# First block: context and latents share nine up products, and the context's mixer moves among the latents' down products

## The edit

The context's up groups 0 and 1 stay alone in the opening, and the latents' groups 0 and 1 follow them alone. Groups 2 to 10 are made for both at once: a `pair` tile holds both sides' 256 columns, and one matmul moves 512 of them, so nine groups of weights are loaded and split once instead of twice. For this the latents' norm, transposes and split come into the opening: `x` is loaded on ScalarE's queue after the context's shape, ScalarE normalizes both tiles inside the opening's stream, and TensorE transposes them in front of the opening's fourth piece pair. The modulation products that stood before the context's groups 4 to 9 stand before the first six groups of the new loop. Then come the context's down halves, then the latents' down halves; the context's norm, mixer products, gates, convolution, keys and states, which stood between the latents' up groups, are dealt out between the pieces of the latents' down products. The latents' hidden rows wait in float32 (in the place of `x`, which is loaded a second time later) and are split during the second down half of the context.

```diff
 PARTS = (10, 11, 12, 13, 16, 17)
...
@@ -270,28 +272,30 @@
         w = I["ffn_w_in"]
         wg, wu, wd = w[0, :, 0:FF], w[0, :, FF:2 * FF], I["ffn_w_out"][0]
         self.opening(wg, wu)
+        for g in range(2):
+            self.mod(MODS[4 + g], (1, None)[g])
+            if g == 0:
+                self.dealt.update({("up", "x", 0, 0): 2, ("up", "x", 0, 1): 5})
+            self.up("x", g, 2, wg, wu)
+            self.settle((6, None)[g])
+            if g == 0:
+                self.turn = 3
         for g in range(2, NG):
-            if 4 <= g < EARLY:
-                self.mod(MODS[g])
-            self.up("c", g, 2, wg, wu)
+            if g < 6:
+                self.mod(MODS[4 + g])
+            self.up("m", g, 4, wg, wu, (), PAIRED.get(g, {}))
             self.settle()
-        self.down("c", 0, 0, 2, wd, 0, 22, {0: (10, 0), 12: (10, 1)})
-        for i in range(2):
-            self.shape("sh0", i)
-        self.summed(10)
-        self.down("c", 0, 1, 2, wd, 0, 22, {0: (11, 0), 12: (11, 1)})
-        for g in range(NG):
-            if g == NG - 1:
-                self.mod_part(12, 0)
-            self.up("x", g, 2, wg, wu)
-            self.settle()
-            if g == 0:
-                self.summed(11)
-            self.beside(g)
-        self.down("x", 0, 0, 2, wd, 0, 22, {4: (12, 1), 16: (13, 0)})
-        self.summed(12)
-        self.widen((9,), "hidden", 2 * NG)
-        self.product(("dn", "x", 0, 1), 2, lambda: self.second_half(wd))
...
-    def beside(self, g):
-
-        w = self.I["w_in"]
-        if g == 2:
-            for i in (2, 3):
-                self.shape("sh1", i)
-        if g == 3:
+    def down_x(self, wd, b):
+
+        w, rows = self.I["w_in"], self.index.setdefault(("dn", "x", 0, 0), [])
+
+        def keyed(*keys):
+            for key, n in keys:
+                self.take(*key, bank=b[n])
+
+        def turned():
+            keyed((("sh1", 2, 0), 0), (("sh1", 2, 1), 1), (("sh1", 3, 0), 2), (("sh1", 3, 1), 3))
+
+        def values():
+            self.dealt.update({("v", "c", 0): b[0], ("v", "c", 1): b[1], ("gin", "c", 0): b[2]})
             self.product(("v", "c"), 2, lambda: self.cols(w, 512, 512))
             self.product(("gin", "c"), 1, lambda: self.cols(w, 1536, 128))
-        if g == 4:
+
+        def columns():
+            self.dealt.update({("u", "c", 0): b[3], ("u", "c", 1): b[0]})
             self.product(("u", "c"), 2, lambda: self.cols(w, 0, 512))
-            self.take("gi", "c")
-            self.take("gf", "c")
-        if g == 6:
-            self.take("TO", "c")
-            for i in (2, 3):
-                self.take("kt", i)
-        if g in (7, 8):
-            for d in DIRECTIONS:
-                for p in range(2):
-                    self.take("st", d, g - 7, p)
+            keyed((("gi", "c"), 1), (("gf", "c"), 2))
+
+        def rest():
+            keyed((("mod2", MODS[12], 0), 0), (("mod2", MODS[13], 0), 1), (("TO", "c"), 4), (("kt", 2), 5), (("kt", 3), 3))
+            for c in range(2):
+                keyed(*((("st", d, c, p), 2 + 2 * d + p) for d in DIRECTIONS for p in range(2)))
+
+        nested = {(0, 8): turned, (0, 12): values, (0, 16): columns, (1, 16): rest}
...
+                if (half, at) in nested:
+                    nested[half, at]()
...
@@ -1011,18 +1060,21 @@
         hi, lo = xT
         nf, per = width // 128, 512 // ntok
         wh, wl = self.split(q)
+        rows = lambda t, k: t[:, k, 0:ntok] if ntok < 512 else t[:, k, :, :]
         for f in range(nf):
             if s == 0 and f % per == 0:
                 self.bank(*key, f // per)
             b = self.t.bank[(*key, f // per)][0]
             o = m.psum[b][:, (f % per) * ntok:(f % per + 1) * ntok]
+            if ntok == 512:
+                o = o.rearrange("p (a n) -> p a n", a=2)
             for k in range(kk):
                 kc, c = s * kk + k, slice(k * width + f * 128, k * width + f * 128 + 128)
                 fin = s == nsub - 1 and k == kk - 1
-                self.mm(o, wh[:, c], hi[:, kc, 0:ntok], kc == 0 and f % per == 0, False)
-                ins = self.mm(o, wh[:, c], lo[:, kc, 0:ntok], False, fin and q in self.t.paired)
+                self.mm(o, wh[:, c], rows(hi, kc), kc == 0 and f % per == 0, False)
+                ins = self.mm(o, wh[:, c], rows(lo, kc), False, fin and q in self.t.paired)
                 if q not in self.t.paired:
-                    ins = self.mm(o, wl[:, c], hi[:, kc, 0:ntok], False, fin)
+                    ins = self.mm(o, wl[:, c], rows(hi, kc), False, fin)
                 if fin and (f % per == per - 1 or f == nf - 1):
                     ins.then_inc(m.full[b], 1)
...
@@ -1184,6 +1229,9 @@
         self.mod()
         for n, (g, kh) in enumerate(OPENING):
             e.wait_ge(m.xt_done, 4 if kh else 2)
+            if n == 3:
+                for i in range(2):
+                    self.shape_z(("sh0", i), i)
             for v in range(2):
                 self.sub_w(2 * n + v, ("up", "c", g), 2 * kh + v, cT, 256, 4, 2, 512)
                 if n == 0:
@@ -1192,15 +1240,24 @@
                     else:
                         self.settle()
 
-        def ahead_c(g):
-            if 4 <= g < EARLY:
+        for g in range(NG):
+            if g < 6:
                 self.mod()
-        self.hidden("c", cT, 2, ahead_c, lambda g: None, between={
-            4: lambda: self.shape_z(("sh0", 0), 0), 7: lambda: self.shape_z(("sh0", 1), 1), 12: lambda: self.summed(10)})
-        self.own(2, 0)
-        self.own(2, 1)
-        self.hidden("x", xT, 0, lambda g: None, self.beside, 6, {(1, 2 * NG - 6 + 4): lambda: self.shape_z(("sh1", 0), 0)},
-                    {12: lambda: self.summed(12)})
+            if g == 0:
+                self.own(2, 0)
+                self.own(2, 1)
+            if g < 2:
+                self.product_w(("up", "x", g), xT, 256, 4, 2, 512)
+            else:
+                self.product_w(("up", "m", g), m.pair, 512, 4, 2, 512)
+            self.settle()
+            if g in (8, 10):
+                self.summed(6 + g // 2)
+        self.hidden("c")
+        self.hidden("x", 6, {(0, 17): lambda: self.context_states(0), (0, 21): lambda: self.context_states(1),
+                             (1, 20): lambda: self.shape_z(("sh1", 0), 0)},
+                    {4: lambda: self.shape_z(("sh1", 2), 2), 5: lambda: self.shape_z(("sh1", 3), 3), 7: self.context_values,
+                     9: self.context_columns, 11: lambda: self.summed(12), 12: lambda: self.summed(13), 14: self.context_keys})
...
@@ -1834,43 +1910,77 @@
             self.modulated(2 + half)
             self.shift(("sh0", 2), half, 0, 1, m.cTh, 0)
             self.shifted(("sh0", 3), half, m.cTh, 1)
-        self.stream(8, between={5: lambda: self.hide("c", 0)})
+        e.dma_start(m.x[:, :, :], m.I["x"].rearrange("(t p) d -> p t d", p=128)).then_inc(m.ld_x, 16)
+        norm = lambda i: self.normalize(m.x[:, i, :], m.z[:, i, :], loaded=m.ld_x)
+        self.stream(8, between={
+            2: lambda: norm(0), 3: lambda: norm(1), 5: lambda: self.hide("c", 0), 6: lambda: self.shape(("sh0", 0), 0, 0, m.xTh),
+            7: lambda: self.shape(("sh0", 1), 0, 0, m.xTh)})
         self.hide("c", 1)
-        for g in range(2, NG):
+        self.hidden(0)
+        for g in range(NG):
             self.stream(4)
-            self.hide("c", g)
-            if g == 2:
-                e.dma_start(m.x[:, :, :], m.I["x"].rearrange("(t p) d -> p t d", p=128)).then_inc(m.ld_x, 16)
-            if g in (6, 7):
-                self.normalize(m.x[:, g - 6, :], m.z[:, g - 6, :], loaded=m.ld_x)
-        self.hidden("c", NG - 1)
-        st = [self.stat() for _ in range(2)]
+            if g < 2:
+                self.hide("x", g)
+            else:
+                self.hide_pair(g)
+            if g != 1:
+                self.hidden(max(g - 1, 1))
+        self.hidden(NG - 1)
+        st, nst = [self.stat() for _ in range(2)], [None] * 2
+
+        def weigh(half):
+            for i in range(2):
+                bank, _ = self.filled("dn", "c", 0, half, i)
+                self.square(st[i][:, half:half + 1], bank[:, :], 1.0 / 16)
+
...
-        for g in range(NG):
-            self.stream(4, between=beside.get(g, {}))
-            self.hide("x", g)
-            self.beside(g)
-        self.hidden("x", NG - 1)
...
+        def scaled(i):
+            self.npool += 1
+            e.wait_ge(m.pool_rstd, self.npool)
+            for half in range(2):
+                c = slice(half * 512, half * 512 + 512)
+                e.activation(m.zx[:, i, c], m.xc[:, i, c], ACT.Copy, scale=nst[i][:, 3:4]).then_inc(m.normed, 1)
...
+        def reload():
+            e.wait_ge(m.hid_done, 2 * NG - 4)
+            e.dma_start(m.x[:, :, :], m.I["x"].rearrange("(t p) d -> p t d", p=128)).then_inc(m.ld_x, 16)
...
+
         self.last(NG, [[("dn", "x", 0, half, i) for i in range(2)] for half in range(2)], 0.5, True,
```

(255 more changed lines are left out.)

128 lines of the change are left out of this document (64 added, 64 removed).

## The program it belongs to

```python
def swiglu(h, w_in, w_out):        # w_in: 1024 x 5632 (gate | up), w_out: 2816 x 1024
    ...
def first_block(...):
    xc = ctx
    for l in range(DEPTH):         # here DEPTH is 1
        mod = (silu(c) @ w_mod[l] + b_mod[l]).reshape(-1, N_MOD, D_MODEL)
        modc = (silu(c_ctx) @ w_mod[l] + b_mod[l]).reshape(1, N_MOD, D_MODEL)
        x = ada_out(x, swiglu(ada_in(x, mod, 0, norm_pre[l, 0]), ffn_w_in[l, 0], ffn_w_out[l, 0]), mod, 0, norm_post[l, 0], 0.5)
        xc = ada_out(xc, swiglu(ada_in(xc, modc, 0, norm_pre[l, 0]), ffn_w_in[l, 0], ffn_w_out[l, 0]), modc, 0, norm_post[l, 0], 0.5)
        p = ada_in(x, mod, 1, norm_pre[l, 1]) @ w_in[l]
        pc = ada_in(xc, modc, 1, norm_pre[l, 1]) @ w_in[l, :, :M_COLS]
        h_lat, h_ctx = mlstm_bidir(p[..., :M_COLS], pc[..., :M_COLS], ...)
        ...                        # mixer output, a second feed-forward of x
    return x
```

## Baseline

| what | value |
|---|---|
| time, median of 3 runs (lowest to highest) | 2011.34 us (2011.26 to 2012.22) |
| the profiled execution: its own time / its span | 2011.61 us / 2009.8 us |
| granted TensorE clock over the span | 1.000 |
| busy share: PE, PEld, DVE, ACT, POOL | 98%, 83%, 67%, 55%, 4% |
| DMA: bytes read, mean rate | 390.40 MB, 195 GB/s |
| landing of a 1024 KB weight load (median by tensor) | 5.0 to 5.9 us |
| first block, context's opening to the latents' last down product | about 28 to 476 us of the span |

### One profiled run, no edit

How to read it: one execution, slowest core, us unless ns; L and a number is a source line. 1 busy time by engine, 2 the same in 40 slices (tenths; PEclk the granted TensorE clock), 3 DMA queues, 4 the chain that set the end, 5 groups by cost and what they waited for, 6 DMA issues and landing times.

```text
span 2009.8 us, 27479 instructions
## 1 busy us (share of the span) xinstructions
PE 1973.6 (98%) x10814; PEld 1674.0 (83%) x10814; DVE 1346.3 (67%) x2184; ACT 1105.2 (55%) x1746; POOL 78.9 (4%) x147
## 2 busy tenths in 40 slices
PE   7999999999999999999999999999999999999998
PEld 4998899987878888888997788888888897778887
DVE  4457676675887556654688896655665587997653
ACT  4444465445674445554656756545654646766552
POOL 0000000001100000000100000000000100000000
PEclk9999999999999999999999999999999999999999
DMA  9797755675377656555643476555756544367551
GB/s 335 255 304 256 246 190 171 216 256 184 122 235 251 199 193 213 181 194 182 201 147 105 148 237 212 189 168 178 218 173 216 191 124 159 126 202 227 188 185 46
DMA packets 282175, 393.23 MB, mean 196 GB/s; under 512 B 9660, under 2 KB 175996, under 8 KB 282048
## 3 DMA queue, kind: packets, MB, share of 16 engines
q1 hardware_dynamic: 277616, 379.62, 57.7%
q0 software_dynamic: 3456, 9.37, 1.4%
q10 hardware_dynamic: 976, 2.49, 0.3%
HBM read 390.40 MB, written 1.05 MB: 195 GB/s over the span
## 4 chain that ended last, share of the span: by engine, by line
PE 81%; DVE 9%; ACT 5%; DMA 2%; issue 2%; SPq 0%; POOL 0%; DVEq 0%; POOLq 0%; ACTq 0%
PE bank L986 20%; PE bank L988 20%; PE bank L987 20%; PE bank L950 19%; DVE junk L2929 2%; DMA raw<-in_ffn_w_in 2%; DVE wlo L2202 2%; DVE wlo L2213 1%; PE bank L1127 1%; ACT whi L1573 1%; PE bank L1035 1%; ACT whi L1583 1%; ACT gate L2135 1%; DVE tm L3088 0%; SPq L735 0%
## 5 line engine op out<-in xcount | busy, mean ns | idle before, releaser
L2202 DVE TENSOR_TENSOR wlo<-raw,whi 128x1024 fp32r<-128x1024 f32 x358 | 433.3, 1224 | 272.6 <-ACT whi L1573 267.0
L1573 ACT ACTIVATE whi<-raw 128x1024 fp32r<-128x1024 f32 x360 | 375.6, 1055 | 373.2 <-PE bank L988 214.4
L986 PE MATMUL bank<-whi,xTh 128*128 128x512 f32 (+1 forms) x1344 | 529.3, 394 | 2.5 <-DVE xTl L2276 2.4
L988 PE MATMUL bank<-whi,xTl 128*128 128x512 f32 (+1 forms) x1344 | 520.8, 388 | 0.0
L987 PE MATMUL bank<-wlo,xTh 128*128 128x512 f32 (+1 forms) x1344 | 520.2, 387 | 0.0
L2213 DVE SCALAR_TENSOR_TENSOR wlo<-raw,cols,whi 128x512 fp32r<-128x512 f32 (+1 forms) x592 | 406.1, 737 | 150.6 <-ACT whi L1583 147.4
L1583 ACT ACTIVATE whi<-raw,cols 128x512 fp32r<-128x512 f32 (+1 forms) x592 | 380.8, 704 | 144.9 <-PE bank L988 110.2
L986 PEld LDWEIGHTS bank<-whi,xTh 128*128 128x128 f32 x1344 | 252.6, 188 | 55.8 <-DVE xTl L2276 3.2
L988 PEld LDWEIGHTS bank<-whi,xTl 128*128 128x128 f32 x1344 | 252.4, 188 | 52.4
L987 PEld LDWEIGHTS bank<-wlo,xTh 128*128 128x128 f32 x1344 | 252.8, 188 | 48.9 <-issue 0.5
L950 PE MATMUL bank<-xTh,whi 128*128 128x256 f32 x696 | 197.0, 285 | 0.0
(11 more groups left out here) (382 smaller groups left out, 2434.2 us busy)
## 6 DMA issues: line engine op xcount, KB each, us to landing
raw<-in_w_in SPq DMA_DIRECT2D x68, 1024.0 KB, 5.2
raw<-in_ffn_w_in SPq DMA_DIRECT2D x132, 512.0 KB, 5.7
raw<-in_ffn_w_gate SPq DMA_DIRECT2D x88, 512.0 KB, 4.1
raw<-in_ffn_w_up SPq DMA_DIRECT2D x88, 512.0 KB, 5.1
raw<-in_ffn_w_down SPq DMA_DIRECT2D x40, 1024.0 KB, 5.0
raw<-in_w_mod SPq DMA_DIRECT2D x36, 1024.0 KB, 5.7
raw<-in_ffn_w_out SPq DMA_DIRECT2D x30, 1024.0 KB, 5.9
raw<-in_w_out SPq DMA_DIRECT2D x12, 1024.0 KB, 5.0
```

The lines of the kernel that those rows point to most:

```text
L986: e.matmul(o, hi[:, kc, sl], wh[:, c], start=at == 0 and k == 0, stop=False)
L988: ins = e.matmul(o, lo[:, kc, sl], wh[:, c], start=False, stop=fin)
L1573: e.activation(wh, raw, ACT.Copy).then_inc(m.whi_done, 1)
L2202: e.tensor_tensor(wl, raw, wh.bitcast(F32), ALU.subtract).then_inc(m.wlo_done, 1)
```

## On the chip

Change in run time: +0.92%.

| | before | changed |
|---|---|---|
| median (lowest to highest) | 2011.3 us (2011.15 to 2012.22) | 2030.38 us (2028.64 to 2031.21) |
| ratio to before | | 1.0092, 95% interval 1.008 to 1.0105 |
| profiled execution: its own time / span | 2011.61 / 2009.8 us | 2028.64 / 2026.6 us |
| mean granted TensorE clock | 1.000 | 0.995 |
| DMA read | 390.40 MB | 372.57 MB |

The changed kernel is 19 us slower. It reads 18 MB less, and VectorE and ScalarE work 47 and 39 us less; none of that was on the path. The profiled execution is the fastest of its four; its span is 16.8 us longer, and all of that lies in the first block.

The account below looks back on a forecast made before the run. The prediction took TensorE to bound the first block: 2011.3 us, less 10 for wider matmuls, plus 11 for the opening, plus 4 for down-stage waits, about 2016 us, range 2006 to 2025; slower by over 0.2% had chance 0.53.

Parts of the forecast that it names:

- TensorE as the bound, and splits and loads without value: First block: TensorE's matmuls bound it from 45 us on; halved splitting and loading of nine groups buys nothing by itself.
- The saving of 10 us from wider matmuls: Nine shared up groups: 864 merged matmuls save 2 x 0.121 - 0.229 = 0.012 us each, about 10 us.
- the 304 matmuls that it took for 256 columns: First block before the change: 36.68 us for 304 matmuls of 256 columns, 0.121 us each.
- The opening, 11 us forecast: Opening: TensorE waits 8 us for x's load and two norms, 2 to 3 us more for the latents' split.
- The latents' down stage, 4 us of waits forecast with 10 as the worst: Latents' down stage: the context's norm, gates, convolution and states moved there bring 4 us of new waits, 0 to 10.

## Looking back

### Why 19 us were lost where 5 were forecast

**Main cause.** The kernel became 19 us slower because two pieces of work that used to run beside long TensorE streams now stand in front of TensorE. In the opening TensorE waits 10 us for the load, norm and split of the latents `x`. In the latents' down stage it waits 11.8 us for the context's gates. Behind both waits it runs for a while at 1.2 GHz instead of 2.4, which costs about 5 us more. The wider matmuls of the shared groups (up groups 2 to 10, one matmul of 512 columns in place of two of 256) give back 11 us. With the norm moved ahead the changed kernel took 2023.63 us, with two VectorE calls of the gate chain moved 2025.4, with both 2019.09, against 2030.38.

The sum over the stretch from 45 us to the transposes that close the latents' down stage (462.11 us before, 479.15 after), from the starts of TensorE's records; "idle" is what the timeline names as such:

| | before | changed | shared groups made of 256-column matmuls |
|---|---|---|---|
| matmuls of the up groups and of the context's u and gin products | 258.3 | 248.8 | 259.6 |
| all other TensorE work | 157.5 | 162.5 | 163.0 |
| idle | 1.1 | 22.7 | 24.4 |
| sum | 416.9 | 433.9 | 447.1 |

The saving is 259.6 - 248.8 = 10.8 us. Idle time adds 22.66 - 1.13 = 21.5 us. The rest, 259.6 - 258.3 = 1.3 us and 162.5 - 157.5 = 5.0 us, is 6.3 us. Most of it is the lower clock: the matmuls that started at 0.50 took 4.8 us more than the same shapes at 1.00, 2.6 us in the opening and 2.1 in the down stage. Two more modulation matmuls in this stretch take 0.5 us; about 1 us is put down to nothing here. Together -10.8 + 21.5 + 6.3 = 17.0 us, the whole shift of that point.

**TensorE as the bound, and splits and loads without value: right.** The forecast gave the halved loads and splits nothing, since TensorE had no idle time. In the shared groups it has none either (208.00 of 208.00 us). With each shared matmul made as two of 256 columns and the loads still halved, the kernel took 2041.39 us, 29.8 us more than before the change.

**The saving of 10 us from wider matmuls: right.** 0.120 us for 256 columns and 0.228 for 512 give 10 to 11 us over 864 pairs; undoing it alone cost 11.0 us. Two readings in the forecast are a little off and change nothing: its rounded figures give 0.013 us a pair and not 0.012, and of the 304 matmuls that it took for 256 columns 16 are the modulation's; the other 288 start 0.1205 us apart. The Trainium skill, "TensorE: Matmul & The Clock Gate", section "Back-to-back issue gap", puts the isolated gap of one matmul at full clock at N / 2.4 ns + 2.5 ns, which is 109.2 and 215.8 ns here. By that an estimate of the saving is 864 x 2.5 ns = 2.2 us. The trace's matmuls, each with a weight load of its own, start 11 to 12 ns further apart than that at both widths, and the measurement decides.

**The opening, 11 us forecast: the waits and their size were right, one step was not.** The forecast saw that TensorE would stand in front of both tiles' transposes from about 51 us, behind two norms in one row on ScalarE. The waits were 3.2 + 4.4 us, then 2.2 us for the split and 0.3 us more, 10.1 us. The load of `x` took 8.4 us to land, not 5 to 6. It shared the DMA engines, whose share was 1.02 in that stretch, with two modulation weight loads of the same size that took 9.6 and 10.4 us; the same load of `x` had taken 7.0 us in the kernel before. It is luck that this miss hardly shows: the load was issued 1.3 us earlier than forecast and each norm took 4.8 us, not 5.1, so the second ended at 60.6 us, where 59 to 60 was forecast. What had no term is the clock: 0.50 from 56 to 66 us.

**The latents' down stage, 4 us of waits forecast with 10 as the worst: the step that failed. It measured 11.8 us.** The forecast priced the context's norm, gates and convolution, which moved into this stage, by VectorE's busy share (49.60 of 72.50 us before); it named their chains, added none up and guessed the rest. A share says nothing about a chain. After the last of the context's products TensorE had five pieces of the latents' down product and two small products, some 16 us of work, and then needed the gates. TensorE's timeline has both ends (the gates' product, and the transposes of the finished gates with the wait before them):

```profile
425.35 1.08 PE L998 MATMUL bank<-g16c,selg 128*64 128x256 f32 x4
...
454.08 0.47 PE L1315 MATMUL bank<-ident,Rc 64*128 64x64 f32 x2 [10.90 <-DVE Rc L2865]
```

This is VectorE's timeline between, in the changed kernel:

```profile
428.77 0.69 DVE L2590 TENSOR_TENSOR z<-bank,gp 128x512 f32<-128x512 f32 x1 [3.87 <-ACT junk L1695]
430.13 0.69 DVE L2590 TENSOR_TENSOR z<-bank,gp 128x512 f32<-128x512 f32 x1 [0.67 <-ACT junk L1695]
431.08 3.50 DVE L2300 TENSOR_TENSOR wlo<-raw,whi 128x1024 fp32r<-128x1024 f32 x3 [0.26 <-ACT whi L1630]
434.49 0.47 DVE L2802 TENSOR_SCALAR Rc<-bank,gb 32x256 f32<-32x256 f32 x1
...
441.95 1.22 DVE L2300 TENSOR_TENSOR wlo<-raw,whi 128x1024 fp32r<-128x1024 f32 x1
443.09 0.41 DVE L2808 SCALAR_TENSOR_TENSOR Rc<-Rc 64x256 f32<-64x256 f32 x1
443.53 0.69 DVE L2496 TENSOR_TENSOR gp<-gp,bank 128x512 f32<-128x512 f32 x1
444.14 1.22 DVE L2300 TENSOR_TENSOR wlo<-raw,whi 128x1024 fp32r<-128x1024 f32 x1
445.27 0.72 DVE L2817 TENSOR_TENSOR_SCAN Rc<-ones,Rc 64x128 f32<-64x128 f32 x2
...
452.31 1.23 DVE L2300 TENSOR_TENSOR wlo<-raw,whi 128x1024 fp32r<-128x1024 f32 x1 [3.75 <-ACT whi L1630]
453.45 0.27 DVE L2864 COPY Rc<-Rc 32x256 f32<-32x256 f32 x1
```

and ScalarE's end of it:

```profile
448.00 0.69 ACT L2006 ACTIVATE Rc<-Rc,mst 64x128 f32<-64x128 f32 x2 [9.30 <-DVE mst L2830]
448.71 1.28 ACT L2013 ACT_TABLE_LOAD   x1
450.00 1.33 ACT L2013 ACTIVATE uc<-uc 128x256 f32<-128x256 f32 x4
451.24 3.88 ACT L1630 ACTIVATE whi<-raw 128x1024 fp32r<-128x1024 f32 x4
```

The gates' product is done on TensorE at 426.4 us. Its bias on VectorE begins at 434.49, since the down product's own evacuation and three weight pieces stand ahead of it. Twelve convolution steps follow (436.48 to 442.03), the log, two more weight pieces, the scan, ScalarE's exponent, a table load of 1.28 us, the silu, a weight piece on both engines, and only then the copy that TensorE waits for. That is 28 us against 16 us of cover. TensorE stops at 443.2 and goes on at 454.08 us. With the convolution moved ahead of the evacuation and the copy ahead of the weight piece, and no work taken away, the waits of the stage fell from 11.8 to 6.3 us and the kernel took 5.0 us less. So about half of the wait came of the order in the chain, with VectorE's load as it was; what the other 6.3 us hang on was not tried.

**The lower clock: no term at all, and it cost about 5 us.** The windows of the changed kernel's opening (stretch, length, busy us and count of PE, PEld, DVE, ACT, POOL; granted clock; DMA share; GB/s):

```profile
51.00:56.00 5.00, 1.43 (x10) 0.85 (x9) 1.77 (x11) 3.00 (x6) 0.00 (x0) 0.97 0.07 23
56.00:61.00 5.00, 0.95 (x5) 0.96 (x6) 2.85 (x11) 2.94 (x7) 0.00 (x0) 0.50 0.01 2
61.00:66.00 5.00, 5.00 (x25) 5.00 (x24) 4.42 (x6) 4.94 (x9) 0.00 (x0) 0.50 0.37 101
66.00:71.00 5.00, 5.00 (x46) 3.77 (x44) 3.65 (x7) 3.10 (x7) 0.00 (x0) 1.00 0.31 109
```

The clock is 0.50 behind the waits, and TensorE starts 25 matmuls in the first 5 us in which it is busy again and 46 in the next 5. It was 0.50 behind the long wait too (449 to 458.3 us). The Trainium skill, "TensorE: Matmul & The Clock Gate", section "What's actually happening", says that the array's clock is gated to half after it has been idle. The trace agrees for the long waits, with 0.50 in the stretches behind them and 1.00 ahead of them; behind the wait of 2.2 us for the split it stayed at 1.00 (66 to 81 us). The cost is not the same in every kernel: with VectorE's order changed in the down stage, or the shared matmuls split, the opening was the same code and had nearly the same waits for the norm, but the clock from 61 to 66 us was 0.79 and 0.83. In the kernel with the norm and the two VectorE calls moved it fell again, to 0.55 and 0.76 behind a wait of 3.1 us, which is part of the 7.5 us by which that kernel is still slower than before.

### What to carry to other kernels

When work moves from beside one stream to beside another, price the new place by its longest chain: list what each in-order engine puts between producer and consumer, its own evacuations and weight pieces included, and set that against the TensorE work that covers it. A busy share of two thirds hid a wait of 11 us here. Add a term for the matmuls behind a long forecast wait at half clock: waits of 3.2, 4.4 and 10.9 us cost some 5 us more here. Look for idle stretches of the engines early in the program: the norm of `x`, moved to where ScalarE and VectorE stood waiting for the opening's loads, took away TensorE's 7.6 us of waits at the price of an opening 2.7 us longer.

### What the runs showed of the hardware

- Two kernels had almost the same wait at the same place, 3.07 and 3.12 us in front of the latents' first up group. With the norm of `x` moved ahead the granted clock stayed at 1.00; with two VectorE calls of the down stage moved as well it was 0.55 in the next 5 us. What decided between them was not tried.
- A load of 1 MB issued while the weight prefetch kept the DMA engines full (share 1.02) took 8.4 us to land; weight loads of that size had a median, by tensor, of 5.0 to 5.9 us over the whole kernel before.
